# Decode units of a hybrid decoder layer: shift, exponentials, sums and the product with the latents one key group on, and GpSimd's fifth low part ahead of its maximum

## The chip, the cores and the metric

The kernel runs on one core of one Trainium2 chip. The metric is the time of one execution on the device in microseconds; the median of three executions is compared. Lower is better.

## What is computed

One layer of a hybrid decoder for a prompt of 512 tokens and for 8 sequences that each decode one token over a past of 4096 cached tokens. The decode attention is the part around the change. For each of the 8 sequences, with 8 heads:

```
lat = concat(cache_lat[pages], lat_new)          # 4097 x 128, gathered by page
kr  = concat(cache_kr[pages], kr_new)            # 4097 x 32
kv  = lat @ w_ukv                                # per head: 64 key, 64 value
k_nope = rms_norm(kv[..., :64], k_nope_g)
sc  = (q_nope . k_nope + q_rope . kr) * SCALE
p   = softmax(sc)
out = p . v
```

The kernel multiplies the probabilities with the latents first, and only the result with the value weights.

## The kernel before, in words

Everything is written out by hand: each engine has its own program, engines meet at semaphores, and the order within an engine is the order of its code. PSUM is used as four tiles of two banks, taken in turn by numbered *jobs*: job j lies in `ps[j % 4]`, `claim` waits until the tile is free, `full` until it is filled.

The decode attention is a series of eight *units*, one for each sequence, with v from 1 to 8 (the loop `unit` on TensorE, VectorE and ScalarE, the loop over v on GpSimd). A unit goes over 33 tiles of 128 keys in nine groups g: eight groups of four tiles and a last group of one (`GT`). For a group:

- TensorE transposes the group's latents and rotary keys two groups ahead (`transposes`, its matmuls are line 836). In groups 7 and 8 these are already groups 0 and 1 of the next sequence. The first of them waits for the fetch of that sequence's latents (`s_lat[0]`, shown as cached_latents0) and keys.
- ScalarE copies the transposed group and rounds it to a high part (`latents`, lines 1512 and 1513). GpSimd subtracts the high part from the full value, which gives the low part (`low_latents`, line 795), also two groups ahead. Both go through three buffers, by g % 3.
- TensorE waits for the group's low part, multiplies the rotary part (line 1169) and then each of the tiles with the key weights in three products, high x high, high x low, low x high (line 1174). ScalarE squares the keys (line 1528), VectorE copies the scores (lines 2006, 2007) and sums the squares (line 2009).

The softmax of the sequence before is done inside the unit, spread over its groups: ScalarE's `rstd_keys` behind group 0; VectorE's `scores_max` behind tile 1 of group 1 (its last instruction, line 1971, gives each partition's maximum); GpSimd's `all_max`, the maximum over all partitions (line 779); VectorE's `shift` (line 1976), which waits for it; ScalarE's `probs` (line 1506); VectorE's `prob_sums` (line 1981); and behind group `PV_AT` TensorE's `pv`, the sum over partitions (line 1130) and the 33 products of probabilities and latents (line 1134), which VectorE's `finish` takes out (lines 1986, 1988). The table `UJ` of job numbers in a unit puts the two jobs of `pv` behind the keys of group `PV_AT`.

There are two buffers for the cached latents, taken by turns. When `pv` has read the former sequence's buffer, GpSimd, in its loop at g == `PV_AT`, waits for that job and fetches the latents of the next unit's sequence into it with two indirect DMAs of 1 MB each, each half the pages (`cached_latents`, line 749). This is done in units 2 to 7. The rotary keys (0.5 MB) are fetched at g == 0.

The program of GpSimd in a unit is thus: low parts 2 and 3, `all_max`, low parts 4, 5 and 6, fetch, low parts 7 and 8, and low parts 0 and 1 of the next sequence.

Of the kernel before, what the change touches and what calls it, by code (L numbers as in the profile page):

```python
# [203 lines left out]
J_DEC = J_FIRST_T + 2  # L204
NG = 9
GT = [4] * (NG - 1) + [1]
UNIT = NG + KTILES + 2
PV_AT = 4


def unit_jobs():
# [3 lines left out]
    for g in range(NG):  # L215
        order.append(("t", g + 2) if g + 2 < NG else ("tn", g + 2 - NG))
        order += [("k", 4 * g + n) for n in range(GT[g])]
        if g == PV_AT:
            order += [("pv", 0), ("den", 0)]
# [10 lines left out]
def unit_job(base, kind, n):  # L230

    if kind == "t" and n < 2:
        return J_FIRST_T + n if base == J_DEC else base - UNIT + UJ["tn", n]
    u = UJ[kind, n]
    if base == J_DEC and u > UJ["pv", 0]:
        return base + u - 2
    if base == J_LAST:
        return base + u - (u > UJ["tn", 0]) - (u > UJ["tn", 1])
    return base + u
# [18 lines left out]
def build(nc, t):  # L258
    with ExitStack() as ctx:
# [55 lines left out]
        def take(n):  # L315
            nonlocal o
            o += n
            assert o <= RB_SIZE, o
            return RB[:, o - n:o]
# [25 lines left out]
        for e in range(2):  # L345
            hb.append(dict(q=take(T), k=take(NP), p=take(10 * P),
                           pt=take(4 * NP).rearrange("p (a n) -> p a n", a=4),
                           v=take(4 * VD), wt=take(P),
# [195 lines left out]
        def full(eng, j, lap=0):  # L544
            eng.wait_ge(psum_full[j % 4], j // 4 + 1 + lap)
# [5 lines left out]
        def free_value(j, lap=0):  # L551
            return j // 4 + 1 + lap
# [164 lines left out]
        def _(pool):  # L717
# [33 lines left out]
            def cached_keys(e, s):  # L751
                fetch(kr_[e][:, 0:PAGES, :], ck, row_of[:, s:s + 1], s_krc[e])

            def cached_latents(e, s):
                for n in range(2):
                    fetch(lat[e][:, n * PAGES // 2:(n + 1) * PAGES // 2, :], cl, half_of[:, n, s:s + 1], s_lat[n][e])
# [14 lines left out]
            def new_key(e, s):  # L771
                nc.gpsimd.tensor_copy(kr_[e][0:1, PAGES, :], newrow[0:1, s, KV:KV + ROPE]).then_inc(s_newc, 1)

            def new_latent(e, s):
                nc.gpsimd.tensor_copy(lat[e][0:1, PAGES, :], newrow[0:1, s, 0:KV]).then_inc(s_newc, 1)

            def all_max(e, v):
                pool.wait_ge(s_mx, v)
                nc.gpsimd.partition_all_reduce(mx[e], mx[e], P, RMAX).then_inc(s_am, 1)
# [6 lines left out]
            def low_latents(v, g):  # L786

                pool.wait_ge(s_tT, NG * (v - 1) + g + 1)
                if g < 2:
                    j = J_FIRST_T + g if v == 1 else J_UNIT1 + UNIT * (v - 3) + UJ["tn", g] if v > 2 else unit_job(J_DEC, "tn", g)  # L790
                else:
                    j = unit_job(J_DEC if v == 1 else J_UNIT1 + UNIT * (v - 2), "t", g)
                pool.wait_ge(psum_free[j % 4], free_value(j))
                c = 4 * P - GT[g] * P
                nc.gpsimd.tensor_tensor(latL[:, g % 3, c:4 * P], turned[:, g % 3, c:4 * P], latH[:, g % 3, c:4 * P].bitcast(F32), ALU.subtract).then_inc(s_lo, 1)  # L795
# [3 lines left out]
            for v in range(1, NS + 1):  # L799
                for g in range(NG):  # L800
                    if 1 < v < NS and g == 0:

                        j = unit_job(J_DEC if v == 2 else J_UNIT1 + UNIT * (v - 3), "t", NG - 1)
                        full(pool, j)
                        cached_keys(v % 2, v)
                        new_key(v % 2, v)
                    if v > 1 and g == 2:
                        all_max(v % 2, v - 1)
                    if g + 2 < NG:
                        low_latents(v, g + 2)  # L810
                    elif v < NS:
                        low_latents(v + 1, g + 2 - NG)
                    if 1 < v < NS and g == PV_AT:
                        full(pool, J_UNIT1 + UNIT * (v - 2) + UJ["pv", 0])
                        cached_latents(v % 2, v)
                        new_latent(v % 2, v)
# [15 lines left out]
        def _(pe):  # L832
# [293 lines left out]
            def pv(j, lap, e, v):  # L1126

                claim(pe, j + 1, lap)
                pe.wait_ge(s_pd, v)
                mm(flat(j + 1)[:, 0:HEADS], ones, pd[e], start=True, stop=True).then_inc(psum_full[(j + 1) % 4], 1)  # L1130
                claim(pe, j, lap)
                for n in range(KTILES):
                    r = GROUP * (n % 4)
                    last = mm(flat(j)[r:r + GROUP, 0:KV], snd_all[e][:, HEADS * n:HEADS * n + GROUP], lat[e][:, n, :], start=(n < 4), stop=(n >= KTILES - 4))  # L1134
                last.then_inc(psum_full[j % 4], 1)
# [17 lines left out]
            def unit(base, lap, e, s, v):  # L1153

                pe.wait_ge(s_kwq, 2 * v)
                for g in range(NG):
# [7 lines left out]
                    for n in range(GT[g]):  # L1164
# [11 lines left out]
                        last.then_inc(psum_full[j % 4], 1)  # L1176
                    if g == PV_AT and base != J_DEC:
                        pv(unit_job(base, "pv", 0), lap, 1 - e, v - 1)
# [109 lines left out]
        def _(act):  # L1288
# [95 lines left out]
            for k in range(LT):  # L1384
                v = st.did(A(AA[:, k, :], TA[:, k, :], ACT.Exp, bias=small[:, 32 + k:33 + k], scale=small[:, 32 + k:33 + k]))
# [129 lines left out]
            def unit(base, lap, e, v):  # L1515

                for g in range(NG):
                    if g + 2 < NG:
                        latents(unit_job(base, "t", g + 2), lap, g + 2)
                    elif base != J_LAST:  # L1520
                        latents(unit_job(base, "tn", g + 2 - NG), lap, g + 2 - NG)
                    for n in range(GT[g]):
                        c = 4 * g + n
                        j = unit_job(base, "k", c)
                        if base != J_DEC or c >= 3:
                            act.wait_ge(s_sqr, KTILES * (v - 1) + c - 2)
                        full(act, j, lap)
                        A(sqd[c % 3].rearrange("p (h n) -> p h n", h=2), ps[j % 4][:, :, 0:4 * NOPE], ACT.Square).then_inc(s_sqd, 1)  # L1528
                    if base != J_DEC and g == 0:
                        rstd_keys(1 - e, v - 1)  # L1530
                    if base != J_DEC and g == 2:
                        probs(1 - e, v - 1)

            for g in range(2):
# [116 lines left out]
        def _(dve):  # L1651
# [57 lines left out]
            v = st.did(V.tensor_tensor(dec, xT[:, :, NP:T], rs[:, NP:T].unsqueeze(1).to_broadcast([P, KT, NS]), MUL))  # L1709
# [40 lines left out]
            v = st.did(V.tensor_scalar(small[:, 20:24], pr("lru_b_a", 0, 4), 0.5, None, MUL))  # L1750
# [46 lines left out]
            v = st.did(V.scalar_tensor_tensor(TI[:, :, :], TI[:, :, :], 1.0, XC[:, :, :], ADD, MUL))  # L1797
# [10 lines left out]
            for k in range(LT):  # L1808
                v = st.did(V.tensor_tensor_scan(TA[:, k, 0:NP], AA[:, k, 0:NP], TI[:, k, 0:NP], 0.0, MUL, ADD))
            v = st.did(V.tensor_tensor(TA[:, :, NP:T], AA[:, :, NP:T], h04, MUL))  # L1810
# [26 lines left out]
            for a in range(5):  # L1837
                j = J_LOUT + a
                n = P if a < 4 else NS
# [157 lines left out]
            def unit(base, lap, e, s_before, s_next, v):  # L1997

                for g in range(NG):
                    for n in range(GT[g]):  # L2000
                        c = 4 * g + n
                        j = unit_job(base, "k", c)
                        dve.wait_ge(s_sqd, KTILES * (v - 1) + c + 1)
                        if n == 0:
                            w = HEADS * GT[g]
                            V.tensor_copy(srd[e][:, HEADS * c:HEADS * c + w], flat(j)[:, KWW:KWW + w]).then_inc(s_snc, 1)  # L2006
                        V.tensor_copy(snd[e][:, HEADS * c:HEADS * c + HEADS].rearrange("p (g h) -> p g h", g=2),  # L2007
                                      ps[j % 4][:, :, 4 * NOPE:KWW]).then_inc(psum_free[j % 4], 1)
                        V.tensor_reduce(ssd[e][:, HEADS * c:HEADS * c + HEADS], sqd[c % 3].rearrange("p (m d) -> p m d", d=NOPE),  # L2009
                                        AX.X, ADD).then_inc(s_sqr, 1)  # L2010
                        if base != J_DEC and (g, n) == (1, 1):
                            scores_max(1 - e, v - 1)
                        if base != J_DEC and (g, n) == (2, 1):
                            shift(1 - e, v - 1)
                    if base != J_DEC:
                        if g == 3:
                            prob_sums(1 - e, v - 1)
                        if g == PV_AT:
                            finish(unit_job(base, "pv", 0), lap, s_before)
                    if g == 6 and s_next is not None:  # L2020
                        split_queries(1 - e, s_next, v + 1)

                dve.wait_ge(psum_free[j % 4], free_value(j, lap))
# [183 lines left out]
```

## Time and profile before

| | |
|---|---|
| Median of three runs | 1120.18 us (1119.37 to 1123.1) |
| The profiled execution | 1124.76 us, its span 1123.0 us |
| TensorE busy | 1005.5 us, 90% of the span |
| VectorE busy | 671.2 us, 60% |
| ScalarE busy | 537.9 us, 48% |
| GpSimd busy | 196.8 us, 18% |
| Mean granted TensorE clock | 0.937 |
| Decode units | from about 308 to 650 us of the span |

PE is TensorE's matmuls and PEld its weight loads; DVE is VectorE, ACT ScalarE, POOL GpSimd. Times of the timeline are microseconds from the start of the span. In a row of the timeline consecutive instructions of one kind are merged: "x5" is five of them, and the length is that of all. The square brackets give the idle time of the engine ahead of the row and what ended it. "issue" is idle time in which the engine waited for nothing that the profile shows. PEclk is the granted TensorE clock, 1.00 for 2.4 GHz and 0.50 for 1.2 GHz.

### The profile page before, as it was taken

Reading aid. Unit: us, or ns where it says so; the run is one execution under the profiler, and the core shown is the slowest. Engines: PE = TensorE matmul, PEld = TensorE weight load, DVE = VectorE, ACT = ScalarE, POOL = GpSimd, SP = SyncE. Lnnn points to the kernel's source line nnn. Section 1 sums busy time; section 2 is a strip of 40 time slices with the busy share of each in tenths; the row PEclk is TensorE's granted clock in tenths of the full one; section 3 lists DMA queues with packets and bytes.
Section 4 is the critical chain, followed back from the end, with each engine's and each line's share of the span. In section 5 each row is a group of like instructions: output and inputs, shape, how many; then the busy total and the mean of one; then the engine's idle time right before and its main releaser. Section 6 shows DMA issues by size and latency. Waiting matters only on the chain.

```text
span 1123.0 us, 21332 instructions
## 1 busy us (share of the span) xinstructions
PE 1005.5 (90%) x7916; PEld 904.9 (81%) x7916; DVE 671.2 (60%) x1553; ACT 537.9 (48%) x875; POOL 196.8 (18%) x202
## 2 busy tenths in 40 slices
PE   6699989999797977978978699799999999999997
PEld 4388755444496977977878689699999999999997
DVE  4591356656676657567557545667777777753212
ACT  3314736555487758658658443344444434322210
POOL 0233231000123422432432202211000010100000
PEclk9699987988899999899899879899999999999999
DMA  8975534000100211211201014222423233263202
GB/s 292 303 244 180 187 117 156 13 10 2 49 18 20 95 50 45 93 34 60 92 21 56 1 38 132 51 76 75 112 75 110 77 94 93 81 177 91 71 3 77
DMA packets 110527, 100.28 MB, mean 89 GB/s; under 512 B 10451, under 2 KB 99454, under 8 KB 108381
## 3 DMA queue, kind: packets, MB, share of 16 engines
q1 hardware_dynamic: 105478, 78.36, 23.5%
q0 software_dynamic: 3456, 20.97, 5.3%
q8 instruction: 36, 0.59, 0.2%
q10 hardware_dynamic: 1539, 0.22, 0.1%
q14 instruction: 18, 0.15, 0.0%
HBM read 96.80 MB, written 2.94 MB: 89 GB/s over the span
## 4 chain that ended last, share of the span: by engine, by line
PE 70%; DVE 9%; ACT 8%; issue 8%; POOL 2%; DMA 1%; ACTq 1%; DVEq 0%; POOLq 0%; SPq 0%
PE ps L841 46%; PE ps L1174 12%; PE ps L836 4%; PE ps L1078 2%; PE ps L866 2%; POOL latents_low L795 2%; DMA RW<-w_ada 1%; PE ps L1134 1%; DVE RB L2009 1%; ACT RB L1528 1%; DVE RB L1893 1%; ACT RB L1512 1%; PE ps L1169 1%; PE ps L1042 1%; PE ps L1059 1%
## 5 line engine op out<-in xcount | busy, mean ns | idle before, releaser
L841 PE MATMUL ps<-normed_high,up_weights_high 128*128 128x260 f32 x704 | 142.7, 284 | 3.6 <-DVE normed_low L1728 3.4
L841 PE MATMUL ps<-normed_high,up_weights_low 128*128 128x260 f32 x704 | 142.3, 284 | 0.0
L841 PE MATMUL ps<-normed_low,up_weights_high 128*128 128x260 f32 x704 | 142.1, 284 | 0.0
L795 POOL TENSOR_TENSOR latents_low<-RB,latents_high 128x512 fp32r<-128x512 f32 (+1 forms) x72 | 86.1, 1202 | 274.6 <-ACT latents_high L1513 224.6
L1174 PE MATMUL ps<-key_weights_high,latents_high 128*128 128x260 f32 x528 | 120.7, 312 | 13.0 <-DVE RB L2007 11.8
L841 PEld LDWEIGHTS ps<-normed_high,up_weights_high 128*128 128x128 f32 x704 | 109.2, 190 | 4.3 <-issue 3.5
L1174 PE MATMUL ps<-key_weights_low,latents_high 128*128 128x260 f32 x528 | 111.4, 294 | 0.0
L1575 ACT ACTIVATE up_weights_high<-RW 128x1024 fp32r<-128x1024 f32 x44 | 46.6, 1060 | 135.4 <-PE ps L841 132.9
L1174 PE MATMUL ps<-key_weights_high,latents_low 128*128 128x260 f32 x528 | 111.3, 294 | 0.0
L841 PEld LDWEIGHTS ps<-normed_high,up_weights_low 128*128 128x128 f32 x704 | 109.0, 189 | 0.0
L841 PEld LDWEIGHTS ps<-normed_low,up_weights_high 128*128 128x128 f32 x704 | 108.8, 189 | 0.0
L1174 PEld LDWEIGHTS ps<-key_weights_high,latents_high 128*128 128x128 f32 x528 | 87.2, 204 | 16.7 <-DVE RB L2007 14.7
L1174 PEld LDWEIGHTS ps<-key_weights_high,latents_low 128*128 128x128 f32 x528 | 86.8, 201 | 0.0
L1174 PEld LDWEIGHTS ps<-key_weights_low,latents_high 128*128 128x128 f32 x528 | 86.8, 201 | 0.0
L2088 DVE TENSOR_TENSOR up_weights_low<-RW,up_weights_high 128x1024 fp32r<-128x1024 f32 x44 | 54.9, 1251 | 34.3 <-ACT up_weights_high L1575 29.9
L1528 ACT ACTIVATE qrot<-ps 128x512 f32<-128x512 f32 x88 | 52.9, 601 | 45.4 <-PE ps L1174 41.7
L841 PE MATMUL ps<-hidden_high,down_weights_high 128*128 128x260 f32 x352 | 71.4, 284 | 1.3 <-issue 1.3
L2006 DVE COPY RB<-ps 128x32 f32<-128x32 f32 (+1 forms) x72 | 13.6, 188 | 96.1 <-ACT qrot L1528 52.4
L841 PE MATMUL ps<-hidden_high,down_weights_low 128*128 128x260 f32 x352 | 70.8, 282 | 0.0
L841 PE MATMUL ps<-hidden_low,down_weights_high 128*128 128x260 f32 x352 | 70.7, 282 | 0.0
L2077 DVE TENSOR_TENSOR d<-ps,modT 128x8 f32<-128x8 f32 x16 | 2.7, 166 | 107.8 <-PE ps L841 107.8
L828 POOL COPY UT<-RW 128x10 f32 x44 | 24.8, 563 | 238.9 <-ACT RW L1601 238.9
(282 smaller groups left out, 2268.4 us busy)
## 6 DMA issues: line engine op xcount, KB each, us to landing
RW<-w_ada SPq DMA_DIRECT2D x24, 1024.0 KB, 7.9
RW<-w_up SPq DMA_DIRECT2D x44, 512.0 KB, 5.0
RW<-w_down SPq DMA_DIRECT2D x8, 1408.0 KB, 7.1
RW<-w_in SPq DMA_DIRECT2D x11, 512.0 KB, 8.3
RB<-w_o SPq DMA_DIRECT2D x8, 512.0 KB, 4.7
RB<-x_prompt SPq DMA_DIRECT2D x2, 1024.0 KB, 7.1
o_y_p<-RB SPq DMA_DIRECT2D x4, 512.0 KB
wuq<-w_uq SPq DMA_DIRECT2D x8, 96.0 KB, 2.1
```

The source lines that it names most:

```text
L795: nc.gpsimd.tensor_tensor(latL[:, g % 3, c:4 * P], turned[:, g % 3, c:4 * P], latH[:, g % 3, c:4 * P].bitcast(F32), ALU.subtract).then_inc ...
L828: nc.gpsimd.tensor_copy(UT[:, bass.ds(FT * g + 2 * i + e, 1), :], UU[e][:, g, NP:UW]).then_inc(s_ut, 1)
L836: return nc.tensor.transpose(out, in_, ident[0:n, 0:n])
L841: last = mm(ps[j % 4][rows[0]:rows[1], h, 0:H], lhsT, src[:, h * H:(h + 1) * H], start=start, stop=stop)
L866: last = mm(flat(j)[32 * g:32 * g + 32, 0:256], cT[:, k, :], ring[:, q if n < 2 else q % 2, kk, 256 * g:256 * g + 256], start=(k == 0), st ...
L1042: last = mm(flat(J.vw[e])[:, VD * a:VD * a + VD], kvT[:, P * a:P * a + P], wukv[:, e, NOPE:P], start=True, stop=True)
L1078: last = mm(flat(J.pv[e])[VD * e:VD * e + VD, P * a:NP], hb[e]["v"][:, VD * a:VD * a + VD], hb[e]["pt"][:, a, P * a:NP], start=(a == 0), s ...
L1174: last = mm(ps[j % 4][:, h, 0:KWW], a[:, g % 3, at:at + P], b[:, e, h, :], start=(i == 0), stop=(i == 2))
L1528: A(sqd[c % 3].rearrange("p (h n) -> p h n", h=2), ps[j % 4][:, :, 0:4 * NOPE], ACT.Square).then_inc(s_sqd, 1)
L1575: A(wuH[:, KT * g:KT * g + KT, :], wup[:, c, KT * g:KT * g + KT, :], ACT.Copy).then_inc(s_whi, 1)
L2006: V.tensor_copy(srd[e][:, HEADS * c:HEADS * c + w], flat(j)[:, KWW:KWW + w]).then_inc(s_snc, 1)
L2088: V.tensor_tensor(wuL[:, KT * g:KT * g + KT, :], wup[:, c, KT * g:KT * g + KT, :], wuH[:, KT * g:KT * g + KT, :].bitcast(F32), SUB).then_i ...
```

## The change

Four edits. `PV_AT` goes from 4 to 5: the jobs of `pv`, the product itself, VectorE's `finish` and GpSimd's fetch of the latents all move one group on. `shift`, `probs` and `prob_sums` move one group on. GpSimd's `all_max` is put behind the low part of group 4 instead of ahead of it. `scores_max` stays where it is.

```diff
--- before.py
+++ after.py
@@ -205,7 +205,7 @@
 NG = 9
 GT = [4] * (NG - 1) + [1]
 UNIT = NG + KTILES + 2
-PV_AT = 4
+PV_AT = 5
 
 
 def unit_jobs():
@@ -804,12 +804,12 @@
                         full(pool, j)
                         cached_keys(v % 2, v)
                         new_key(v % 2, v)
-                    if v > 1 and g == 2:
-                        all_max(v % 2, v - 1)
                     if g + 2 < NG:
                         low_latents(v, g + 2)
                     elif v < NS:
                         low_latents(v + 1, g + 2 - NG)
+                    if v > 1 and g == 2:
+                        all_max(v % 2, v - 1)
                     if 1 < v < NS and g == PV_AT:
                         full(pool, J_UNIT1 + UNIT * (v - 2) + UJ["pv", 0])
                         cached_latents(v % 2, v)
@@ -1528,7 +1528,7 @@
                         A(sqd[c % 3].rearrange("p (h n) -> p h n", h=2), ps[j % 4][:, :, 0:4 * NOPE], ACT.Square).then_inc(s_sqd, 1)
                     if base != J_DEC and g == 0:
                         rstd_keys(1 - e, v - 1)
-                    if base != J_DEC and g == 2:
+                    if base != J_DEC and g == 3:
                         probs(1 - e, v - 1)
 
             for g in range(2):
@@ -2010,10 +2010,10 @@
                                         AX.X, ADD).then_inc(s_sqr, 1)
                         if base != J_DEC and (g, n) == (1, 1):
                             scores_max(1 - e, v - 1)
-                        if base != J_DEC and (g, n) == (2, 1):
+                        if base != J_DEC and (g, n) == (3, 1):
                             shift(1 - e, v - 1)
                     if base != J_DEC:
-                        if g == 3:
+                        if g == 4:
                             prob_sums(1 - e, v - 1)
                         if g == PV_AT:
                             finish(unit_job(base, "pv", 0), lap, s_before)
```

GpSimd's program in the second unit. The rows begin with low part 3's predecessor, low part 2; line 779 is the maximum over partitions with a configuration ahead of it, the ISA row of line 795 is the configuration for the subtraction behind it, and the `128x128` row is the low part of the one-tile group 8:

```order
 L795 TENSOR_TENSOR latents_low<-RB,latents_high 128x512 [waits psum_free2,latents_transposed_copied]
 L795 TENSOR_TENSOR latents_low<-RB,latents_high 128x512 [waits psum_free3,latents_transposed_copied]
+L795 TENSOR_TENSOR latents_low<-RB,latents_high 128x512 [waits psum_free0,latents_transposed_copied]
 L779 ISA
 L779 ISA RB<-RB 128x8 [waits partition_max_done]
 L795 ISA
-L795 TENSOR_TENSOR latents_low<-RB,latents_high 128x512 [waits psum_free0,latents_transposed_copied]
 L795 TENSOR_TENSOR latents_low<-RB,latents_high 128x512 [waits psum_free1,latents_transposed_copied]
 L795 TENSOR_TENSOR latents_low<-RB,latents_high 128x512 [waits psum_free2,latents_transposed_copied]
-L749 DMA RW<-cache_kv_latent,half_of 128x2048 [waits psum_full3]
+L795 TENSOR_TENSOR latents_low<-RB,latents_high 128x512 [waits psum_free3,latents_transposed_copied]
+L749 DMA RW<-cache_kv_latent,half_of 128x2048 [waits psum_full0]
```

Low part 4 stands ahead of the maximum, and low part 7 ahead of the fetch, whose wait is for the product's job.

TensorE's program around the product in the second unit, before. The rows begin with the last matmuls of group 4:

```order
836 L1174 MATMUL ps<-key_weights_high,latents_low 128x260 x2
837 L549 REGISTER_ALU
838 L1130 MATMUL ps<-RB,cst 128x8 [waits decode_prob_sums_done,psum_free0]
839 L1134 MATMUL ps<-RW,RB 32x128 [waits psum_free3]
840 L1134 MATMUL ps<-RW,RB 32x128 x32
841 L836 MATMUL ps<-cst,RW 128x128 [waits psum_free1]
842 L836 MATMUL ps<-cst,RW 128x128 x4
843 L1163 REGISTER_ALU [waits psum_free1]
844 L1169 MATMUL ps<-QBD,RB 128x32 [waits psum_free2,latents_low_done]
```

The product is followed by the transposes for group 7 and by group 5. And in the changed kernel, beginning with the last matmuls of group 5:

```order
856 L1174 MATMUL ps<-key_weights_high,latents_low 128x260 x2
857 L549 REGISTER_ALU
858 L1130 MATMUL ps<-RB,cst 128x8 [waits decode_prob_sums_done,psum_free1]
859 L1134 MATMUL ps<-RW,RB 32x128 [waits psum_free0]
860 L1134 MATMUL ps<-RW,RB 32x128 x32
861 L836 MATMUL ps<-cst,RW 128x128 [waits new_token_tile_done,psum_free2]
862 L836 MATMUL ps<-cst,RW 128x128
863 L1163 REGISTER_ALU [waits psum_free2]
864 L1169 MATMUL ps<-QBD,RB 128x32 [waits psum_free3,latents_low_done]
```

The product is now followed by the transposes for group 8 and by group 6. Behind group 6, in both kernels, stand the first transposes of the next sequence, which wait for its latents and keys:

```order
880 L1174 MATMUL ps<-key_weights_high,latents_low 128x260 x2
881 L1142 ISA [waits psum_free3]
882 L836 MATMUL ps<-cst,RW 128x128 [waits cached_latents0_in0,cached_keys_in0]
883 L836 MATMUL ps<-cst,RW 128x128 x4
```

These four rows read the same before and in the change; what lies between the product and them is one group less.

## Rows read from the trace of the kernel before

**Rows 1.** Waits, 340:650 us, all engines: waiter, line, releaser: us, times, longest us.
```profile
POOL latents_low L795 <- issue: 50.0, 7, 7.6
...
POOL RB L779 <- issue: 41.6, 7, 6.2
...
PE ps L1169 <- POOL latents_low L795: 33.9, 7, 5.3
```

**Rows 2.** GpSimd's timeline, 470:514 and 600:660: start us, us, line, operation [idle before <-releaser].
```profile
476.80 1.29 POOL L795 TENSOR_TENSOR latents_low<-RB,latents_high 128x512 fp32r<-128x512 f32 x1 [2.08 <-ACT latents_high L1513]
...
484.26 0.40 POOL L779 PARTITION_ALL_REDUCE RB<-RB  x1 [6.16 <-issue]
...
491.93 3.73 POOL L795 TENSOR_TENSOR latents_low<-RB,latents_high 128x512 fp32r<-128x512 f32 x3 [7.28 <-issue]
...
500.61 1.19 POOL L749 DMA_INDIRECT RW<-cache_kv_latent,half_of  x1 [4.95 <-PE ps L1134]
...
503.30 1.28 POOL L795 TENSOR_TENSOR latents_low<-RB,latents_high 128x512 fp32r<-128x512 f32 x1
...
643.98 0.40 POOL L779 PARTITION_ALL_REDUCE RB<-RB  x1 [10.25 <-DVE RB L1971]
```

**Rows 3.** TensorE's timeline, from 474:508, 580:600 and 714:727, columns as in rows 2.
```profile
487.53 0.73 PE L836 MATMUL ps<-cst,RW 128*128 128x128 f32 x5
...
493.24 0.64 PE L1169 MATMUL ps<-QBD,RB 128*128 x2 [4.97 <-POOL latents_low L795]
...
497.94 0.28 PE L1130 MATMUL ps<-RB,cst 128*128 128x8 f32 x2
...
498.15 2.15 PE L1134 MATMUL ps<-RW,RB 128*32 128x128 f32 x66
...
500.24 0.77 PE L836 MATMUL ps<-cst,RW 128*128 128x128 f32 x5
...
503.92 0.38 PE L836 MATMUL ps<-cst,RW 128*128 128x128 f32 x2
...
507.23 0.71 PE L836 MATMUL ps<-cst,RW 128*128 128x128 f32 x5
...
583.32 2.15 PE L1134 MATMUL ps<-RW,RB 128*32 128x128 f32 x66
...
592.41 0.71 PE L836 MATMUL ps<-cst,RW 128*128 128x128 f32 x5
...
714.35 4.37 PE L836 MATMUL ps<-cst,RB 16*128 16x16 f32 x44 [2.38 <-DMA RB<-state_ffn_conv]
```

**Rows 4.** Source line 779, 476:485 and 630:660: count, ns min/median/max, first to last start.
```profile
L779 POOLq MODIFY_POOL_CONFIG  x2: 9/9/9, 478.3 to 478.3; - x2
...
L779 POOLq MODIFY_POOL_CONFIG  x2: 8/8/8, 633.9 to 634.0; - x2
```

**Rows 5.** VectorE's timeline, from 478:486 and 640:650.
```profile
479.81 0.63 DVE L1971 TENSOR_REDUCE RB<-RB 128x8 f32<-128x264 f32 x1
...
484.69 0.43 DVE L1976 TENSOR_TENSOR RB<-RB 128x264 f32<-128x264 f32 x1 [1.49 <-POOL RB L779]
...
643.22 0.62 DVE L1971 TENSOR_REDUCE RB<-RB 128x8 f32<-128x264 f32 x1
```

**Rows 6.** Source line 749: first latents fetch at 500.61, then key fetch at 514.40.
```profile
DMA to landing us min/median/max: 5.8/5.8/5.8
...
DMA to landing us min/median/max: 4.3/4.3/4.3
```

**Rows 7.** ScalarE's timeline, 477:481: high part of group 4.
```profile
479.15 0.60 ACT L1513 ACTIVATE latents_high<-ps 128x512 fp32r<-128x512 f32 x1
```

**Rows 8.** Three stretches: length, busy by engine, PEclk, DMA share, GB/s.
```profile
493.24:496.65 3.41, 3.41 (x16) 3.41 (x17) 0.59 (x3) 0.60 (x1) 2.42 (x2) 0.51 0.00 0
...
536.17:541.02 4.85, 4.85 (x22) 4.85 (x23) 1.61 (x5) 1.25 (x3) 2.42 (x2) 0.51 0.00 0
...
714.35:718.70 4.35, 4.35 (x44) 4.26 (x44) 4.35 (x4) 1.25 (x2) 4.35 (x4) 0.58 0.63 157
```

## Prediction

> **What bounds the kernel now.** I read the page first: TensorE is busy for most of the span and the chain that ended last runs through it, so TensorE's idle stretches are what a reordering could win or lose. The view of waits over the decode units then says who makes TensorE idle there: GpSimd's low parts, 33.9 us in 7 waits, the longest 5.3 us [rows 1]. The same view shows GpSimd itself idle for 41.6 us before seven all-reduces and for 50.0 us before the seven low parts behind them, both as "issue": it waited for no other engine. So each unit from the second on has one hole of about 5 us on TensorE, and its cause is a block of time on GpSimd.
>
> One unit in detail, the fifth [rows 2]. GpSimd ends the low part of group 3 at 476.80 + 1.29 = 478.09. The all-reduce starts at 484.26 (6.16 us idle) and takes 0.40. The low part of group 4 starts at 491.93 (7.28 us idle); three stand in that row at 3.73/3 = 1.24 us each. TensorE had finished the transposes for group 6 at 487.53 + 0.73 and starts group 4 only at 493.24, after 4.97 us idle [rows 3]. From the end of low part 3 to TensorE's restart it is 493.24 - 478.09 = **15.15 us**.
>
> What are the 6.16 and 7.28 us? A change of GpSimd's code, as two rows tell [rows 4]: the configuration instruction of the all-reduce's line runs at 478.3, right behind low part 3 (478.09) and before VectorE has the maximum at 479.81 + 0.63 = 480.44 [rows 5]. So the 6.16 us look like a load that starts when the low part ends. The eighth all-reduce bears this out: configured at 633.9, it starts at 643.98 [rows 2], 0.14 us after its maximum (643.22 + 0.62 = 643.84) [rows 5]. There the load lay behind it already, and the maximum costs no further 6 us. The change back (7.28 us) lies behind every all-reduce.
>
> Last, what follows on TensorE [rows 3]. Group 4 starts at 493.24; the probability sums' matmul stands at 497.94, the probabilities times latents end at 498.15 + 2.15 = 500.30: call this P, 7.06 us after the restart. GpSimd issues the fetch of the next sequence's latents at 500.61 = P + 0.31 [rows 2], since these matmuls are the last readers of that buffer. The first half lands 5.8 us after its issue [rows 6], at P + 6.1. TensorE wants it for the next unit's first transposes, at 507.23 = P + 6.93; it wants just this half, as the order of instructions shows (the wait on cached_latents0). So the fetch is hidden now, with **0.8 us to spare**. The last fetching unit reads the same: 592.41 - (583.32 + 2.15) = 6.94 us [rows 3].
>
> **The change part by part.** No instruction is added or removed; all of it is order.
>
> *Low part 4 ahead of the all-reduce* (units 2 to 8, seven times). TensorE can now do group 4 during the code change, and the restart that waits is group 5's. A group with its transposes takes 503.92 - 500.24 = 3.68 us [rows 3], which would be the gain, 7 x 3.68 = 25.8 us, if the block stayed where it is. It does not. Low part 4 needs ScalarE's high part, done at 479.15 + 0.60 = 479.75 [rows 7]; as low part 3 followed its high part by 0.14 us, low part 4 runs from 479.89 to 481.18 (1.29 us). The code change begins there: 481.18 - 478.09 = 3.09 us later. The block of 15.15 us behind it is the same, so group 5 starts at 493.24 + 3.09 = 496.33, and P is 7.06 us behind that, 503.39: **3.09 us later than now**, having done one group more (3.68 us) ahead of it. Net gain 0.59 us a unit. TensorE's hole shrinks only to 496.33 - (488.26 + 3.68) = 4.4 us, so I leave the clock behind it as it is now.
>
> *Shift, exponentials and sums one group on.* The all-reduce now ends at about 484.66 + 3.09 = 487.75, and VectorE would wait for it at the old place for over 4 us instead of 1.49 [rows 5]; moved on by four tiles (an estimate: 3.68 us, a group's time) it waits about 1 us. That may hold TensorE for as much inside group 4. It costs nothing, because 4.4 us of idling stand behind group 4. The exponentials and sums follow on ScalarE and VectorE while TensorE idles, long before the product at 501.
>
> *The product one group on* (seven times on TensorE). Its own 2.4 us (497.94 to 500.30) only move. But the fetch waits for it on GpSimd, and TensorE's order between the product and the next unit's first transposes loses group 5. Of what was between, transposes for group 8 and group 6 are left: 507.23 - 503.92 = 3.31 us, less the 0.06 by which the product's tail overlaps: TensorE is there at P + 3.25. The half lands at P + 0.31 + 5.8 = P + 6.1. **A new wait of 2.86 us** opens, in each unit that fetches, 2 to 7. These transposes now start at P' + 6.1 = (P + 3.09) + 6.1 = P + 9.2 instead of P + 6.93: 2.27 us later, with the gain above already inside. Everything behind them to the next unit's low part 4 is in line on TensorE, so the delays add: 6 x 2.27 = 13.6 us. Unit 8 fetches nothing and keeps its 0.59: **+13.0 us**.
>
> *GpSimd's queue behind the fetch.* Low part 7 is now ahead of the fetch instead of behind it, and low part 8 stands behind. From the first fetch to the next low part it is 503.30 - 500.61 = 2.69 us [rows 2]: low part 8 is there at P' + 3 + 0.5, and TensorE wants it only after the late transposes and group 7, at P' + 6.1 + 3.6. Free, even with 2 us more.
>
> *The clock.* Behind the hole at 493.24 the granted clock is 0.51 for 3.41 us [rows 8], that is 1.2 GHz instead of 2.4, which loses 1.7 us. The new hole of 2.9 us has no twin in the decode units. The nearest row is the 2.38 us hole before 714.35 [rows 3], with a granted clock of 0.58 behind it [rows 8], though TensorE had little to do before it too. Bounds: no loss, or what the worst shown hole leaves: behind 536.17 the clock stays at 0.51 for 4.85 us [rows 8], a loss of 2.4, 6 x 2.4 = 14.6 us. I take one stretch in four of six, nearer to the full loss, since the one near row shows the fall: 4 x 1.7 = **+6.8 us**.
>
> Sum: 13.0 + 6.8 = +19.8 us. The profiled execution took 1124.76 us (span 1123.0), 4.6 above the median of the runs, so it would become 1144.6; against the median 1120.18 I predict **1140.0 us**.
>
> A rule speaks to the landing. The Trainium skill (DMA: Bandwidth & Descriptors, Anatomy of one DMA — SWDGE (gpsimd) path) fits a GpSimd DMA as about 2 us plus its bytes at 436 GB/s, 4.4 us for this 1 MB; the trace shows 5.8. By the rule the new wait would be about 1.5 us, the step 0.87 us a unit, and the sum before the clock +4.6 us.
>
> **The rivals.**
> *The fetch lands sooner* (7%). Half as many bytes, the key fetch, land after 4.3 us [rows 6]. If the latents did so too, the transposes would start at P + 3.09 + 4.6 = P + 7.7: 0.77 x 6 - 0.59 = +4.0 us, 1124.2 without clock loss. Against it: 5.8 in the shown unit, under the same conditions, with nothing else moving then.
> *The code change hangs on the maximum, not on the low part; faster* (4%). All-reduce minus maximum is 484.26 - 480.44 = 3.82 us; if the load began with the maximum, low part 4 would delay the block by only 481.18 - 480.44 = 0.74 us. P moves by 0.74, the transposes by 0.74 + 6.1 - 6.93 = -0.1 us, unit 8 gains 2.9, and the first hole shrinks to 2.0 us, which may spare one half-clock stretch in each of two or three units: -3.5 to -8 us, about 1115. It decides wherever the block moves by under 0.8 us. For it: in this unit 6.16 us from the low part and 3.82 from the maximum describe the same start. Against it: the configuration at 478.3 and the 0.14 us of the eighth.
> *The longer half-clock stretch behind each new hole* (7%): 13.0 + 14.6 = +27.6, 1147.8. For it: the hole at 536.17; against it: the new hole is only 2.9 us.
> *The change does not do what it says*: ruled out by the order of instructions, which shows each move in all seven units.
>
> **How the numbers follow.** Forecast 82%, rivals 7, 4 and 7%. The range reaches from the sum with little clock loss and the run-to-run scatter, +9, to the longer stretches with the same scatter, +30: 1129 to 1150. A measurement of this kernel tells about 0.3%, 3.4 us. Faster 0.04; same 0.06 (most of the first rival); slower 0.90.
>
> **What would show it.** In the waits, a new one of TensorE's transposes (line 836) for a DMA on the cached latents, six times, 2.5 to 3 us each; the wait for GpSimd's low part still seven times, 4 to 4.5 us, now ahead of group 5; from low part 4's end to the all-reduce 6 us; unit period 45 us or more, where two units now take 592.41 - 507.23 = 85.2 us [rows 3]. The forecast is wrong if the all-reduce follows low part 4 by 4 us or less, or if no transposes wait for the fetch.

## The result, and the profile after

The changed kernel takes **1144.27 us** (median of 4 runs, 1137.37 to 1146.32) against 1121.34 us for the kernel before in the same comparison: ratio 1.0181, 95% interval 1.0145 to 1.0216. By the medians it is 22.9 us slower; the ratio, to which the interval belongs, makes it 20.3 us (16.3 to 24.2). The forecast was 19.8 us slower, 1140.0 us with a range of 1129 to 1150.

| | before | after |
|---|---|---|
| Median | 1121.34 us | 1144.27 us |
| The profiled execution, its span | 1124.76 us, 1123.0 us | 1146.32 us, 1144.5 us |
| TensorE waits for GpSimd's low parts | 33.9 us in 7 | 35.4 us in 7 |
| TensorE waits for the fetch of the latents | none | 16.4 us in 6 |

The page's head: the span grows by 21.5 us, and TensorE's busy time by 10.4 us with the same 7916 matmuls, which is what a lower clock looks like.

```profile
span 1144.5 us, 21320 instructions
...
PE 1015.9 (89%) x7916; PEld 914.7 (80%) x7916; DVE 672.6 (59%) x1553; ACT 538.7 (47%) x875; POOL 195.0 (17%) x202
```

The waits of the decode units, the same view as [rows 1] (stretch 340:680; waiter, line, releaser: us, times, longest us):

```profile
POOL latents_low L795 <- issue: 51.0, 7, 7.7
...
POOL RB L779 <- issue: 41.5, 7, 6.0
...
PE ps L1169 <- POOL latents_low L795: 35.4, 7, 5.5
...
PE ps L836 <- DMA RW<-cache_kv_latent,half_of: 16.4, 6, 3.0
```

The first three answer to [rows 1] and have hardly moved. The last is new: the transposes of line 836 wait for the DMA of the cached latents, six times, 3.0 us at most.

GpSimd in the fifth unit, answering to [rows 2] (start us, us, operation, idle before and releaser):

```profile
486.40 1.29 POOL L795 TENSOR_TENSOR latents_low<-RB,latents_high 128x512 fp32r<-128x512 f32 x1 [2.09 <-ACT latents_high L1513]
...
489.49 1.28 POOL L795 TENSOR_TENSOR latents_low<-RB,latents_high 128x512 fp32r<-128x512 f32 x1 [1.80 <-ACT latents_high L1513]
...
496.68 0.39 POOL L779 PARTITION_ALL_REDUCE RB<-RB  x1 [5.91 <-issue]
...
504.66 3.72 POOL L795 TENSOR_TENSOR latents_low<-RB,latents_high 128x512 fp32r<-128x512 f32 x3 [7.59 <-issue]
...
514.65 1.19 POOL L749 DMA_INDIRECT RW<-cache_kv_latent,half_of  x1 [6.26 <-PE ps L1134]
```

Low part 3 ends at 486.40 + 1.29 = 487.69, low part 4 at 489.49 + 1.28 = 490.77, 3.08 us later. The all-reduce follows low part 4 by 5.91 us, as it followed low part 3 by 6.16 before. The row at 504.66 is now low parts 5, 6 and 7. The fetch is issued at 514.65.

TensorE in the same unit, answering to [rows 3]:

```profile
487.13 0.73 PE L836 MATMUL ps<-cst,RW 128*128 128x128 f32 x5
...
496.07 0.71 PE L836 MATMUL ps<-cst,RW 128*128 128x128 f32 x5
...
499.94 0.73 PE L836 MATMUL ps<-cst,RW 128*128 128x128 f32 x5
...
506.05 0.63 PE L1169 MATMUL ps<-QBD,RB 128*128 x2 [5.37 <-POOL latents_low L795]
...
512.20 2.15 PE L1134 MATMUL ps<-RW,RB 128*32 128x128 f32 x66
...
520.54 0.74 PE L836 MATMUL ps<-cst,RW 128*128 128x128 f32 x5 [2.73 <-DMA RW<-cache_kv_latent,half_of]
```

The rows are the transposes for groups 4, 6 and 7, the restart with group 5 (it was group 4) 506.05 - 490.77 = 15.28 us behind low part 4, the product, which ends at 514.35, and the next sequence's first transposes at 520.54, 6.19 us behind the product's end where it was 6.93. They wait 2.73 us, until the half fetched at 514.65 has landed.

VectorE in that unit, answering to [rows 5]:

```profile
489.40 0.63 DVE L1971 TENSOR_REDUCE RB<-RB 128x8 f32<-128x264 f32 x1
...
497.11 0.43 DVE L1976 TENSOR_TENSOR RB<-RB 128x264 f32<-128x264 f32 x1 [0.70 <-POOL RB L779]
```

The maximum is ready at 490.03, before low part 4 has ended (490.77), so the all-reduce at 496.68 is 6.65 us behind the maximum, where it was 3.82: it keeps its distance from the low part, not from the maximum. VectorE waits 0.70 us at the shift's new place.

The clock behind each of the six new waits, the same view as [rows 8], each stretch from the transposes' restart over group 7 (length, busy by engine, PEclk, DMA share, GB/s):

```profile
378.69:383.93 5.24, 5.24 (x31) 5.24 (x32) 1.41 (x5) 2.85 (x5) 1.28 (x1) 0.67 0.35 147
...
425.32:430.53 5.21, 5.21 (x31) 5.21 (x32) 1.75 (x7) 2.88 (x5) 1.28 (x1) 0.67 0.37 157
...
473.14:478.34 5.20, 5.20 (x32) 5.20 (x32) 1.75 (x7) 2.88 (x5) 1.28 (x1) 0.67 0.42 169
...
520.54:524.22 3.68, 3.68 (x31) 3.68 (x32) 1.19 (x5) 2.75 (x5) 1.29 (x1) 1.00 0.54 216
...
566.18:571.40 5.22, 5.22 (x31) 5.22 (x32) 1.56 (x5) 2.85 (x5) 1.28 (x1) 0.67 0.33 138
...
613.33:618.53 5.20, 5.20 (x32) 5.20 (x32) 1.62 (x5) 2.93 (x5) 1.28 (x1) 0.67 0.33 135
```

In five of six the mean granted clock is 0.67 and the stretch takes 5.2 us; in one it is 1.00 and the same work takes 3.68 us. So a fall costs 1.53 us here, five times 7.7 us.

The whole loss can be split into waiting and clock, too. The same columns for the units from the second on, from GpSimd's one-tile low part in unit 1 to its eighth all-reduce, before and after:

```profile
333.50:643.98 310.48, 258.93 (x2333) 249.86 (x2332) 198.60 (x621) 211.67 (x392) 99.03 (x101) 0.94 0.15 51
...
332.01:666.26 334.25, 268.56 (x2333) 258.84 (x2332) 199.96 (x621) 212.81 (x392) 98.65 (x101) 0.91 0.14 48
```

The stretch is 23.8 us longer. TensorE does the same 2333 matmuls in 9.6 us more, at a granted clock of 0.91 instead of 0.94, and idles for 65.7 us instead of 51.6, 14.1 us more.

### The profile page after: what moved, and what is told of

It reads as the page before. It is cut to its first block, busy times and chain, and to the rows that moved or that the text cites. A ratio compares the mean times of both kernels' runs of the same rounds, so it can differ in the third digit from the quotient of the medians.

```text
span 1144.5 us, 21320 instructions
## 1 busy us (share of the span) xinstructions
PE 1015.9 (89%) x7916; PEld 914.7 (80%) x7916; DVE 672.6 (59%) x1553; ACT 538.7 (47%) x875; POOL 195.0 (17%) x202
## 4 chain that ended last, share of the span: by engine, by line
PE 69%; DVE 10%; ACT 8%; issue 6%; DMA 4%; POOL 1%; ACTq 1%; SPq 0%; DVEq 0%; POOLq 0%
PE ps L841 45%; PE ps L1174 12%; PE ps L836 4%; DMA RW<-cache_kv_latent,half_of 3%; PE ps L866 2%; PE ps L1078 2%; DVE RB L1893 1%; PE ps L1134 1%; DVE RB L2009 1%; ACT qrot L1528 1%; ACT RB L1512 1%; PE ps L1169 1%; PE ps L1042 1%; ACT latents_high L1513 1%; POOL latents_low L795 1%
## 5 line engine op out<-in xcount | busy, mean ns | idle before, releaser
L1174 PE MATMUL ps<-key_weights_high,latents_high 128*128 128x260 f32 x528 | 124.4, 320 | 9.3 <-DVE RB L2007 8.0
L1174 PE MATMUL ps<-key_weights_low,latents_high 128*128 128x260 f32 x528 | 114.7, 301 | 0.0
L1174 PE MATMUL ps<-key_weights_high,latents_low 128*128 128x260 f32 x528 | 114.1, 300 | 0.0
L1174 PEld LDWEIGHTS ps<-key_weights_high,latents_high 128*128 128x128 f32 x528 | 90.8, 212 | 12.7 <-DVE RB L2007 10.5
L1174 PEld LDWEIGHTS ps<-key_weights_low,latents_high 128*128 128x128 f32 x528 | 90.3, 209 | 0.0
L1174 PEld LDWEIGHTS ps<-key_weights_high,latents_low 128*128 128x128 f32 x528 | 89.9, 208 | 0.0
L1528 ACT ACTIVATE krT<-ps 128x512 f32<-128x512 f32 x88 | 53.1, 604 | 50.5 <-PE ps L1174 48.2
L836 PE MATMUL ps<-cst,RW 128*128 128x128 f32 x336 | 50.1, 279 | 21.1 <-DMA RW<-cache_kv_latent,half_of 16.4
```

What stands on the lines that cost most here:

```text
L836: return nc.tensor.transpose(out, in_, ident[0:n, 0:n])
L1174: last = mm(ps[j % 4][:, h, 0:KWW], a[:, g % 3, at:at + P], b[:, e, h, :], start=(i == 0), stop=(i == 2))
```

## The experiments

Ratios are to the kernel before, measured again beside each set of experiments on the same chip (medians 1121.39 us for numbers 1, 3, 4 and 5, 1122.17 us for the others); 4 to 10 runs of each variant.

**1. Without the fetches.** Is the loss the wait for the fetch, or the moved softmax?

```diff
-                        cached_latents(v % 2, v)
...
-                    pe.wait_ge(s_lat[0][e], 8 * (v + 1 - e))
+                    pe.wait_ge(s_lat[0][e], 16)
...
-                    pe.wait_ge(s_lat[1][e], 8 * (v + 1 - e))
+                    pe.wait_ge(s_lat[1][e], 16)
```

> The changed kernel without the six fetches of cached latents in the loop (units 2 to 7): sequences 3 to 8 reuse the latents that lie in the buffers, so that part of the computation is left out; all matmuls and waits for the product stay. Theory (the loss is TensorE's new wait for the late fetch, 16.4 us in six waits, and the half clock behind five of them, 5 x 1.7 = 8.5 us): 1144.3 - 24.9 = 1119 us, 1115 to 1123, a little under the kernel before. Rival (the loss comes from the softmax steps moved one group on, or from the block on GpSimd): it stays within 5 us of 1144.

Measured: 1118.13 us, ratio 0.9967 (0.9944 to 0.9991). The waits (340:660; the line numbers are one lower, and GpSimd's wait for the product now stands before the copy of the new latent):

```profile
PE ps L1168 <- POOL latents_low L795: 34.1, 7, 5.4
...
POOL RW L775 <- PE ps L1133: 31.3, 6, 6.1
```

TensorE's wait for the low parts is as before, and its wait for a DMA is gone, since there is none. 26 us come back, as against 24.9 expected, which leaves the kernel 3.3 us under the kernel before. The moved softmax costs nothing that these times would show.

**2. The control.** The same edit in the kernel before.

> Control: the kernel before without the six fetches of cached latents in the loop; sequences 3 to 8 reuse the latents in the buffers, so that part of the computation is left out. Theory (before, the fetch is hidden with 0.8 us to spare): no change, 1121 us, 1118 to 1124. Rival (the fetches cost time by themselves, by GpSimd's issues or by their traffic, so that the run of the changed kernel without fetches proves nothing about a wait): 5 us or more faster.

Measured: 1121.20 us, ratio 0.9996 (0.9975 to 1.0018). The fetches cost nothing where they are covered, so experiment 1 took away a wait and not a load.

**3. The maximum back ahead of low part 4.**

```diff
+                    if v > 1 and g == 2:
+                        all_max(v % 2, v - 1)
                     if g + 2 < NG:
                         low_latents(v, g + 2)
                     elif v < NS:
                         low_latents(v + 1, g + 2 - NG)
-                    if v > 1 and g == 2:
-                        all_max(v % 2, v - 1)
```

> The changed kernel with GpSimd's maximum ahead of low part 4 again, the rest as in the change. Theory (the code change starts with the end of the low part ahead of it, so having low part 4 first only gained 3.68 - 3.09 = 0.59 us a unit): 7 x 0.59 = 4 us over the changed kernel, 1148 us, 1143 to 1153, the six waits for the latents unchanged at 2.5 to 3 us. Rival (the block hangs on the maximum): 7 x (3.68 - 0.74) = 21 us over it, about 1165.

Measured: 1148.42 us, ratio 1.0245 (1.0215 to 1.0274), 4.2 us over the changed kernel, whose ratio was 1.0181. Its waits (340:680):

```profile
PE ps L1169 <- POOL latents_low L795: 33.6, 6, 6.0
...
PE ps L836 <- DMA RW<-cache_kv_latent,half_of: 16.7, 6, 3.0
...
PE ps L1169 <- issue: 6.2, 1, 6.2
```

The fetch is as late as in the change, 16.7 us in six. The third row is the seventh wait of this kind, which the view puts down to no engine: with it TensorE waits 39.8 us ahead of these groups instead of 35.4. Putting low part 4 first is thus worth some 4 us, and not the 25.8 us of a block that stays in place: the block on GpSimd moved with it. The two ratios were measured in different comparisons and their intervals just overlap, so by the times alone the 4 us are not shown, and only the rival's 21 us are excluded. The traces do show them: the stretch from unit 1's last low part to the eighth all-reduce takes 338.70 us (327.20:665.90) against 334.25 in the change, 4.4 us more, as the waits have it.

**4. The maximum's move alone.**

```diff
-                    if v > 1 and g == 2:
-                        all_max(v % 2, v - 1)
                     if g + 2 < NG:
                         low_latents(v, g + 2)
                     elif v < NS:
                         low_latents(v + 1, g + 2 - NG)
+                    if v > 1 and g == 2:
+                        all_max(v % 2, v - 1)
```

> The kernel before with only GpSimd's low part 4 ahead of its maximum: product, shift, probabilities and sums stay where they were. Theory: the maximum ends at 487.75 in the unit shown, VectorE waits about 4.5 us for it at the shift and holds TensorE inside group 3 for about 4 us instead of 0.8; group 4 and the product then run without a wait, and group 5 restarts at 496.3 or right behind the product, near 497.5. The next sequence's transposes come at 504 instead of 507.2, the fetch issued behind low part 6 at 497.5 lands at 503.3 and is just hidden: 1121 - 7 x 3.1 = 1099 us, 1095 to 1108. Rival (the shift's wait on VectorE costs as much as low part 4 wins): 1118 to 1124.

Measured: 1109.44 us, ratio 0.9902 (0.9868 to 0.9936): faster than the kernel before, but by 12 us and not by 22. The waits (340:660), then TensorE in the fifth unit:

```profile
PE ps L1174 <- DVE RB L2007: 33.6, 14, 3.8
...
DVE RB L1976 <- POOL RB L779: 31.2, 8, 4.5
```

```profile
478.25 0.80 PE L1174 MATMUL ps<-key_weights_high,latents_high 128*128 128x260 f32 x2 [3.69 <-DVE RB L2007]
...
479.28 0.64 PE L1174 MATMUL ps<-key_weights_high,latents_low 128*128 128x260 f32 x2
```

VectorE waits at the shift as expected (up to 4.5 us), and TensorE stands still inside group 3 for 3.69 us instead of idling ahead of group 4. What I had left out is the clock behind this hole: from 478.25 on two matmuls take 0.64 us instead of 0.40, and the mean granted clock is 0.50 up to 483.38, over 5.13 us, which is 2.6 us lost. The kernel before loses 1.7 us behind its hole in the unit shown; the clock's fall had moved along with the hole, and my forecast for the time behind it had none. With the product between groups 4 and 5, the fetch is covered, and no wait for it appears.

**5. The product back at group 4, the rest of the change kept.**

```diff
-PV_AT = 5
+PV_AT = 4
```

> The changed kernel with PV_AT = 4 again: product and fetch at group 4, the other moves kept. Theory: the product now lies in TensorE's hole ahead of group 5, the fetch is issued behind low part 6, about 1.1 us after group 5's restart, and lands 5.8 us later, while TensorE needs 6.4 us (8.0 with half clock) to the next sequence's transposes: hidden. Those transposes come at low part 4's end + 15.15 + 8.0, that is 504.3 in the unit shown where before has 507.2, 2.9 us less a unit: 1121 - 18 = 1103 us, 1096 to 1110. Rival (the moved softmax steps cost): 1121 or more. Rival (the fetch behind low part 6 is late as well): 1115 to 1125, with waits of TensorE for the cached latents.

Measured: 1097.04 us, ratio 0.9775 (0.9746 to 0.9804). The profiled execution took 1104.5 us, the longest of five. TensorE in its fifth unit, then GpSimd:

```profile
483.66 0.36 PE L1130 MATMUL ps<-RB,cst 128*128 128x8 f32 x2 [3.02 <-DVE RB L1981]
...
487.70 0.77 PE L836 MATMUL ps<-cst,RW 128*128 128x128 f32 x5
...
494.70 0.71 PE L836 MATMUL ps<-cst,RW 128*128 128x128 f32 x5
```

```profile
484.43 2.50 POOL L795 TENSOR_TENSOR latents_low<-RB,latents_high 128x512 fp32r<-128x512 f32 x2 [6.83 <-issue]
...
488.07 1.19 POOL L749 DMA_INDIRECT RW<-cache_kv_latent,half_of  x1 [1.14 <-PE ps L1134]
```

One number undone turns 22.9 us of loss into 24 us of gain, 6 us more than the 18 expected; where these 6 us come from stays open. The product (from 483.66) now lies in TensorE's hole ahead of group 5, which GpSimd's code change causes. The fetch is issued at 488.07 and the transposes run at 494.70, 6.63 us later, without a wait. In all six units together the wait for the fetch is 0.4 us. New is a wait of 3.02 us for VectorE's sums ahead of the product, and the product runs at half clock.

**6. TensorE kept busy during the new wait.** How much of the loss is the clock?

```diff
-            def transposes(j, lap, e, v, g):
+            def transposes(j, lap, e, v, g, fill=False):

                 claim(pe, j, lap)
+                for n in range(22 if fill else 0):
+                    mm(ps[j % 4][:, 0, 0:KWW], kwH[:, 1 - e, 0, 0:P], kwH[:, 1 - e, 1, :], start=True, stop=True)
...
-                        transposes(unit_job(base, "tn", g + 2 - NG), lap, 1 - e, v + 1, g + 2 - NG)
+                        transposes(unit_job(base, "tn", g + 2 - NG), lap, 1 - e, v + 1, g + 2 - NG, base != J_DEC and g + 2 == NG)
```

> The changed kernel with 22 idle matmuls of 128x260 (0.12 us each, 2.6 us) in TensorE's program ahead of the wait for the cached latents, in units 2 to 7; they write into the PSUM tile that the transposes then overwrite. The wait of 2.5 to 3.0 us is filled, its end stays where it is. Theory: the granted clock no longer falls behind it (it fell in five of six), which gives back 5 x 1.7 = 8.5 us: 1144 - 8.5 = 1136 us, 1132 to 1140, and about 14 us over the kernel before remain as pure waiting. Rival (the clock loss is not on the path): 1142 to 1147.

Measured: 1133.85 us, ratio 1.0119 (1.0091 to 1.0147). That is 10.4 us under the changed kernel by the medians and 7 us by the two ratios (1.0181 - 1.0119 = 0.0062), which come from different comparisons. TensorE in the second unit, then the clock behind the filled wait of the fourth (467.53:471.20, columns as above):

```profile
374.05 2.76 PE L1141 MATMUL ps<-key_weights_high 128*128 128x260 f32 x22
...
377.17 0.74 PE L836 MATMUL ps<-cst,RW 128*128 128x128 f32 x5 [0.36 <-DMA RW<-cache_kv_latent,half_of]
```

```profile
467.53:471.20 3.67, 3.67 (x32) 3.67 (x32) 1.18 (x5) 2.74 (x5) 1.29 (x1) 1.00 0.54 217
```

The 22 matmuls take 2.76 us, nearly all of the wait; 0.36 us are left of it here. Behind it the clock is 1.00 and group 7 takes 3.67 us; the five others read 3.7 us, too. So 7 to 10 of the 20 to 23 us are the clock, and the rest is the wait itself. The trace gives more, 12.6 us:

```profile
330.38:652.03 321.65, 273.04 (x2465) 263.78 (x2464) 198.62 (x621) 212.67 (x392) 98.97 (x102) 0.94 0.14 50
```

This stretch took 334.25 us in the change. 7.7 of the 12.6 us are the clock behind the six waits. 2.6 us are the clock behind the seven old holes (group 5 itself takes 35.33 us in seven instead of 37.91), and 2.2 us are shorter waits for the low parts (33.2 us instead of 35.4). Whether the fill brought these last two, or the scatter between two executions, one trace of each does not tell.

**7. The sums earlier, on the faster version.** In number 5 the product waits for the sums.

```diff
-                    if base != J_DEC:
-                        if g == 4:
+                        if base != J_DEC and (g, n) == (4, 1):
                             prob_sums(1 - e, v - 1)
+                    if base != J_DEC:
                         if g == PV_AT:
```

> The kernel with PV_AT = 4 and the other moves of the change (1097 us), with VectorE's probability sums behind tile 1 of group 4 instead of behind the whole group. There TensorE waits 3.0 us for the sums and runs the product at half clock. Theory: the product starts about 3 us earlier inside the hole, TensorE then waits for low part 5 at 485.7 in the unit shown (group 5 starts there at 488.3), and the fetch, issued behind low part 6 at 487.2, lands at 493.0 as against transposes at 494.7 now: 1.7 us less a unit, 1097 - 12 = 1085 us, 1082 to 1092, with waits for low part 5 of 2 to 3 us. Rival (product and low part 5 were not the limit): 1095 to 1099.

Measured: 1085.83 us, ratio 0.9694 (0.9654 to 0.9733). TensorE in the fifth unit, then the waits (340:640):

```profile
473.08 0.36 PE L1130 MATMUL ps<-RB,cst 128*128 128x8 f32 x2 [1.68 <-DVE RB L1981]
...
477.36 0.47 PE L1169 MATMUL ps<-QBD,RB 128*128 x2
...
484.07 0.71 PE L836 MATMUL ps<-cst,RW 128*128 128x128 f32 x5
```

```profile
PE ps L1130 <- DVE RB L1981: 18.5, 8, 6.7
...
PE ps L836 <- DMA RW<-cache_kv_latent,half_of: 2.3, 4, 0.7
...
PE ps L1169 <- POOL latents_low L795: 2.1, 4, 0.7
```

The wait for the sums is down to 1.68 us and not gone, and what is left of the wait for low parts is 2.1 us in all, not 2 to 3 us a unit: the product, held up by the sums, ends about when low part 5 is there. In four units the fetch is late again, by 2.3 us in all. The time agrees, the split of it doesn't.

**8. Low part 5 by VectorE.**

```diff
-                        low_latents(v, g + 2)
+                        if v == 1 or g + 2 != 5:
+                            low_latents(v, g + 2)
...
+                            low_by_vector(unit_job(base, "t", 5), lap, v)
                             shift(1 - e, v - 1)
...
+            def low_by_vector(j, lap, v):
+
+                dve.wait_ge(s_tT, NG * (v - 1) + 6)
+                dve.wait_ge(psum_free[j % 4], free_value(j, lap))
+                V.tensor_tensor(latL[:, 2, :], turned[:, 2, 0:4 * P], latH[:, 2, :].bitcast(F32), SUB).then_inc(s_lo5, 1)
```

TensorE waits on a semaphore of its own for group 5 (`s_lo5`), and its counts for the other groups are adjusted.

> The kernel of e8_sums_early with VectorE making the low part of group 5 (units 2 to 8) ahead of its shift, so GpSimd's code change no longer stands before group 5. Theory: group 4, product, group 5 run without a hole (group 5 at 483.0 instead of 485.7), and what then ends last is the fetch, issued behind low part 6, landing at 491.7 for transposes wanted at 489.5: 3.0 us less a unit than with PV_AT = 4 alone, 1097 - 20 = 1077 us, 1072 to 1087, with waits of TensorE for the cached latents of about 2 us. Rival (VectorE's additional 0.7 us holds the key groups): no faster than e8_sums_early.

Measured: 1083.41 us, ratio 0.9668 (0.9641 to 0.9695), not told apart from number 7. TensorE in the fifth unit, then GpSimd (line numbers are a few higher):

```profile
467.91 0.36 PE L1132 MATMUL ps<-RB,cst 128*128 128x8 f32 x2 [1.68 <-DVE RB L1994]
...
472.50 0.31 PE L1176 MATMUL ps<-QBD,RB 128*128 x2
...
478.90 0.71 PE L838 MATMUL ps<-cst,RW 128*128 128x128 f32 x5
```

```profile
469.95 1.26 POOL L796 TENSOR_TENSOR latents_low<-RB,latents_high 128x512 fp32r<-128x512 f32 x1 [6.77 <-issue]
...
472.09 1.19 POOL L750 DMA_INDIRECT RW<-cache_kv_latent,half_of  x1 [0.88 <-PE ps L1136]
```

The expectation was wrong in what ends last. In this unit the transposes do not wait for the latents: fetched at 472.09, they are used at 478.90, 6.81 us later; in all units together the wait is 0.5 us in two, not 2 us in each. The product starts at 467.91 after 1.68 us for the sums, as in number 7, and group 5 follows it; low part 5 was no longer the limit there. VectorE's lag is what is left in the unit shown. In the five others that fetch, the fetch follows low part 6 by 0.18 us (issued at 360.02, 396.95, 434.84, 510.91 and 547.86), so there GpSimd's block still sets the fetch, and not the product. A step that brings the sums forward further was not tried.

## Why the prediction was right

The direction, the mechanism and the size came out: +19.8 us forecast, +22.9 us by the medians and +20.3 us (16.3 to 24.2) by the ratio. By its steps:

- *The block follows low part 4.* Forecast 3.09 us later, measured 3.08; block 15.15 us forecast, 15.28 measured in that unit. Number 3 puts the worth of the whole edit at 4 us, as 7 x 0.59 had it. The rival that hung the code change on the maximum is refuted by the maximum, ready at 490.03: 3.82 us behind it, or behind low part 4's end at 490.77, the all-reduce would have started by 494.6, and it started at 496.68.
- *TensorE's hole shrinks to 4.4 us.* Wrong: it is 5.37 us in that unit and 35.4 us in seven instead of 33.9. I had set the shift's wait inside group 4 and left the 0.77 us in group 3 and its tail where they were; that wait is gone, so the transposes for group 6 start 496.07 - 487.13 = 8.94 us behind those for group 4 instead of 10.0, and TensorE has the more to idle. It costs nothing, as the restart is set by GpSimd.
- *Shift, exponentials and sums cost nothing.* Shown by number 1, to within its interval.
- *The new wait.* Forecast 2.86 us in six units, 17.2 us; measured 16.4 us. The sum without the clock was +13.0 us; TensorE's idle time in the traces grew by 14.1 us, and number 6, with the clock kept up, leaves 11.7 us over the kernel before by the medians of its comparison and 13.4 by its ratio. Shown by number 1 (it goes with the fetches) and number 5 (it goes with the product's place), with number 2 as the control.
- *The clock.* Forecast 6.8 us, a fall in four of six; it fell in five of six, 7.7 us by the stretches, and filling the wait gave back 7 to 10 us. TensorE's busy time in the traces grew by 9.6 us: the 7.7, 1.1 us behind the old holes (37.91 us instead of 36.79 for the group behind each), and 0.8 us that I can't place. So this term was 1 to 3 us too small. It was a choice between bounds of 0 and 14.6 us, from one row with a hole of 2.38 us; that it came out this near is in part luck.
- *The landing.* The rule that the prediction weighed (the Trainium skill, DMA: Bandwidth & Descriptors, Anatomy of one DMA — SWDGE (gpsimd) path) would have made the wait 1.5 us. The changed kernel's trace gives 5.8, 5.8 and 6.0 us from issue to landing for the three fetches whose landing it shows (issued at 419.42, 514.65 and 607.16), and the wait was 2.5 to 3.0 us; here the measurement decides.

What neither the change nor I used at first is that TensorE's hole can hold the product. With low part 4 first, the hole lies ahead of group 5, just where the product stood. The change carried the product on to behind group 5 together with the softmax, and only the softmax needed to move. The best version measured, number 8, is 3.3% faster than the kernel before, number 7 3.1%.

## What to carry to other kernels

Before a step is moved later, ask what it releases, and how much cover that has: here 0.8 us of slack stood against a move of 3.7 us, and no wait in the profile of before pointed to it. Here GpSimd's block of idle time around one all-reduce started when the low part ahead of it ended, so what was put ahead delayed the whole block behind by as much (3.08 us); look in the trace for what such a block follows before you count on its staying in place. And when a hole can't be closed, put work into it that doesn't wait for what ends it: the same change with the product left in its place won 24 us instead of losing 23.

## What the runs showed of the hardware

- GpSimd's block around the all-reduce starts when the instruction ahead of it ends, not when its data are ready. The configuration for the all-reduce ran at 478.3 before and at 490.9 after, right behind the low part (478.09 and 490.77), and the all-reduce followed the low part by 5.7 to 6.2 us in units 2 to 8 of both kernels; in the unit shown its maximum was ready 3.8 us earlier before and 6.65 us after. The way back to the next low part took 6.8 to 7.7 us. The all-reduce between them takes 0.40 us, and up to 0.69 us in number 8. "Change of code" is my name for these stretches: the profile shows them as idle time behind a configuration instruction, with no DMA packet in 477 to 493 of before, and not what is done in them.
- Behind the new holes of 2.5 to 3.0 us the granted clock fell in five of six. The length alone did not decide: 2.47 us ahead of 473.14 were followed by 0.67, 2.74 us ahead of 425.32 by 0.67, and 2.73 us ahead of 520.54 by 1.00.
- The fall behind the new holes cost 7.7 us in the changed kernel's trace, beside 16.4 us of waiting for the fetch. Matmuls that nobody reads, run during the wait, kept the clock at 1.00 behind all six.
